# Order of the dense and gathered expert work: gathers paced, two steps of U products first, rows alternating

**Profile.** One profiled execution on the slowest core, in us unless ns is written; L12 is line 12 of the kernel. 1 busy time (PEld: TensorE's weight loads), 2 busy tenths in 40 slices (PEclk: granted clock), 3 DMA queues, 4 the chain that ended last, 5 costly groups with the idle time before them and its releaser, 6 DMA issues.

```text
span 2276.3 us, 28127 instructions
## 1 busy us (share of the span) xinstructions
PE 2034.5 (89%) x10160; PEld 1507.2 (66%) x10160; DVE 1490.6 (65%) x3140; ACT 470.5 (21%) x920; POOL 1128.5 (50%) x921
## 2 busy tenths in 40 slices
PE   5899999998798898878893799999999999999895
PEld 4788875776697785657782566666666666666563
DVE  2652013025572447583697999999999999987767
ACT  3122223122261321561330201010100001000000
POOL 3344432426301453232475276867676767675562
PEclk9999999998999999989997699999999999999898
DMA  9555312213501131100315399999999999999995
GB/s 244 167 172 186 111 37 102 93 54 133 191 21 28 52 104 37 56 1 29 138 38 195 129 410 414 413 414 413 413 413 414 412 411 409 414 405 414 413 413 236
DMA packets 127907, 520.75 MB, mean 229 GB/s; under 512 B 13969, under 2 KB 18497, under 8 KB 111041
## 3 DMA queue, kind: packets, MB, share of 16 engines
q0 software_dynamic: 73728, 268.47, 29.7%
q1 hardware_dynamic: 48096, 240.66, 28.6%
q10 hardware_dynamic: 5984, 10.44, 2.0%
HBM read 512.17 MB, written 7.34 MB: 228 GB/s over the span
## 4 chain that ended last, share of the span: by engine, by line
PE 34%; DVE 31%; DMA 18%; POOL 9%; issue 6%; ACT 2%; another core or an unknown queue 1%; SPq 0%; DVEq 0%; ACTq 0%; POOLq 0%; PEld 0%; PEldq 0%
PE ps L740 22%; DVE work L1848 6%; DVE tables L1848 5%; DMA ring<-in_peer_u,hT 5%; DMA ring<-in_peer_v,hT 5%; POOL work L2307 3%; POOL ring L2307 3%; DMA work<-in_peer_v,hT 3%; DVE ring L1806 2%; PE ps L768 2%; DMA ring<-in_ada_w 2%; POOL w_lo L2228 2%; PE ps L823 2%; DVE ring L1824 1%; DMA work<-in_peer_u,hT 1%
## 5 line engine op out<-in xcount | busy, mean ns | idle before, releaser
L2228 POOL TENSOR_TENSOR w_lo<-ring,w_hi 128x1024 fp32r<-128x1024 f32 (+2 forms) x132 | 311.8, 2370 | 495.7 <-ACT w_hi L1924 469.1
L1056 PE MATMUL ps<-work,tmp 128*128 128x512 f32 x1024 | 468.6, 612 | 23.6 <-DVE tmp L1868 23.6
L1045 PE MATMUL ps<-hT,work 128*128 128x256 f32 x2048 | 456.7, 381 | 6.0 <-DMA work<-in_u_steps 6.0
L1045 PEld LDWEIGHTS ps<-hT,work 128*128 128x128 f32 x2048 | 391.7, 191 | 87.0 <-issue 34.2
L1056 PEld LDWEIGHTS ps<-work,tmp 128*128 128x128 f32 x1024 | 195.6, 196 | 250.3 <-issue 249.8
L2307 POOL DMA_INDIRECT ring<-in_peer_u,hT x136 | 182.8, 1344 | 105.4 <-DVE hT L1824 48.3
L1924 ACT ACTIVATE w_hi<-ring 128x1024 fp32r<-128x1024 f32 (+2 forms) x132 | 136.7, 1041 | 460.4 <-PE ps L740 329.3
L740 PE MATMUL ps<-w_hi,x_hi 128*128 128x512 f32 (+2 forms) x544 | 210.7, 387 | 23.4 <-DVE work L1264 8.8
L2307 POOL DMA_INDIRECT ring<-in_peer_v,hT x138 | 177.1, 1283 | 99.0 <-issue 35.3
L740 PE MATMUL ps<-w_lo,x_hi 128*128 128x512 f32 (+2 forms) x544 | 209.0, 384 | 0.0
L2307 POOL DMA_INDIRECT work<-in_peer_v,hT x118 | 151.8, 1286 | 84.3 <-issue 29.9
(11 more groups left out here) (340 smaller groups left out, 3418.0 us busy)
## 6 DMA issues: line engine op xcount, KB each, us to landing
work<-in_u_steps SPq DMA_DIRECT2D x64, 1024.0 KB
work<-in_peer_v SPq DMA_DIRECT2D x64, 1024.0 KB
ring<-in_a_w_in SPq DMA_DIRECT2D x48, 512.0 KB, 4.1
ring<-in_ada_w SPq DMA_DIRECT2D x48, 512.0 KB, 4.9
ring<-in_a_w_out SPq DMA_DIRECT2D x16, 512.0 KB, 3.6
ring<-in_b_w_in SPq DMA_DIRECT2D x16, 512.0 KB, 5.1
ring<-in_peer_w_q SPq DMA_DIRECT2D x16, 512.0 KB, 3.9
ring<-in_c_in SPq DMA_DIRECT2D x12, 512.0 KB, 3.9
```

The lines of the kernel that those rows point to most:

```text
L1045: mm = pe.matmul(ps[:, 4 + s, j * DT:(j + 1) * DT], u_ring[:, s, j, k, :], hT[:, k, GATHERED * P:T], start=(k == 0), stop=(k == KD - 1))
L1056: mm = pe.matmul(ps[:, 2 * t + half, :], tmp[:, s, j * DT + t * P:j * DT + (t + 1) * P], v_ring[:, s, j, half * BANK:(half + 1) * BANK], s ...
L2228: pool.tensor_tensor(w_lo[q % NPIECE][:, 0:n], ring[:, at:at + n], w_hi[q % NPIECE][:, 0:n], ALU.subtract).then_inc(w_split, 1)
```

**Timings so far.**

| what | value |
|---|---|
| median of the runs | 2268.29 us |
| profiled execution: its own time | 2278.08 us |
| its span | 2276.3 us |
| PE, DVE, ACT, POOL busy | 89%, 65%, 21%, 50% |
| mean granted TensorE clock | 0.947 |
| DMA volume | 520.75 MB, of which gathers 268.47 MB |
| one U or V step | 1024.0 KB, 64 of each |
| DMA in the slices 24 to 39 of 40 | 405 to 414 GB/s (the last slice 236) |

**Computes.**

```python
eidx = jnp.take_along_axis(cidx, fpos, axis=-1).reshape(C, PEER_HEADS * PEER_TOPK)
g = jax.nn.softmax(fv, axis=-1).reshape(C, PEER_HEADS * PEER_TOPK)
u = u_tab[eidx]
a = jax.nn.gelu(jnp.einsum('ted,td->te', u, hb).astype(jnp.float32), approximate=False)
coef = (g * a).astype(hb.dtype)
vv = v_tab[eidx]
return jnp.einsum('te,ted->td', coef, vv)
```

**Patch.** The first 15 gathers wait one by one for the one-hots of the first spread, where only one had waited. The four products that zeroed PSUM go, and the first V product starts the sums itself. U products run two steps ahead of the V products, the first two ahead of the spread, and so do the first two gelus. U loads are asked for in another order. Gathered V rows alternate between the two tiles, and each waits for the one before the last instead of the last; both tiles are put out at the end.

```diff
         wide_iota = consts[:, 0:NKEYS * TWIN // 2].bitcast(F16).rearrange("p (i t) -> p i t", t=TWIN)
         hot_i = [twins(ring[:, 8192 + b * 1024:8192 + (b + 1) * 1024]) for b in range(2)]
         hot_j = [[twins(v) for v in vs] for vs in ((ysum[:, 0:256], ysum[:, 256:512]), (spare[:, 0:256], spare[:, 256:512]))]
-        g_rest = tmp[:, 0, 0:DT]
+        g_rest = spare[:, 0:DT]
         experts = [ring[:, r * D:(r + 1) * D] for r in range(NRING)] + [W(9216 + r * D, D) for r in range(NEXPERTS - NRING)]
 
 
...
             sp.wait_ge(routed, 2)
             for n in range(2):
                 load_v(n, n)
-            with sp.Fori(1, STEPS // 2) as turn:
+            for n in range(2):
+                sp.wait_ge(u_done, n + 1)
+                load_u(n + 2, n)
+            with sp.Fori(1, STEPS // 2 - 1) as turn:
                 for b in range(2):
                     n = turn * 2 + b
-                    sp.wait_ge(u_done, n - 1)
-                    load_u(n, b)
-                    sp.wait_ge(v_done, n + 1)
+                    sp.wait_ge(v_done, n - 1)
                     load_v(n, b)
+                    sp.wait_ge(u_done, n + 1)
+                    load_u(n + 2, b)
+            for n in range(STEPS - 2, STEPS):
+                sp.wait_ge(v_done, n - 1)
+                load_v(n, n % 2)
             for t in range(NT):
                 sp.wait_ge(out_ready, t + 1)
                 sp.dma_start(out[t * P:(t + 1) * P, :], xres[:, t, :]).then_inc(stored, 16)
...
                                        hT[:, k, GATHERED * P:T], start=(k == 0), stop=(k == KD - 1))
                 mm.then_inc(u_done, 1)
 
-            def dense_v(n, s, load, last=False):
+            def dense_v(n, s, load, first=False, last=False):
 
                 pe.wait_ge(v_loaded[s], load)
                 pe.wait_ge(dense_coef, n + 1)
...
                             mm = pe.matmul(ps[:, 2 * t + half, :],
                                            tmp[:, s, j * DT + t * P:j * DT + (t + 1) * P],
                                            v_ring[:, s, j, half * BANK:(half + 1) * BANK],
-                                           start=False, stop=last and j == PAIR - 1, skip_group_check=True)
+                                           start=first and j == 0, stop=last and j == PAIR - 1, skip_group_check=True)
                 mm.then_inc(v_done, 1)
 
 
-            drained(pe, "pqT", 2 * PEER_H - 1)
-            dense_u(0, 16)
+            for n, before in enumerate((("pqT", 2 * PEER_H - 1), ("peer_s", 2 * PEER_H - 2))):
+                assert jobs(*before)[0] == 4 + n
+                drained(pe, *before)
+                dense_u(n, 16)
 
             pe.wait_ge(picked, 2 * PEER_H - 1)
             for i in range(3):
...
             for b in range(NB):
                 last = max(j for j in jobs.number.values() if j % NB == b)
                 pe.wait_ge(bank_free[b], last // NB + 1)
-            pe.wait_ge(y_zero, GATHERED)
-            for b in range(2 * DENSE):
-                pe.matmul(ps[:, b, :], r_y[0][:, 0:P], r_y[0][:, 0:BANK], start=True, stop=True)
-
             pe.sem_inc(spread_summed, 2)
-            pe.sem_inc(v_done, 2)
             with pe.Fori(0, RSTEPS // 2) as turn:
                 for s in range(2):
                     spread_gates(turn * 2 + s, s)
+            for n in range(2):
+                spread_gates(n + RSTEPS, n)
+                dense_v(n, n, 16, first=n == 0)
+                dense_u(n, 32)
             for q in range(REGIONS):
-                with pe.Fori(0, RSTEPS // 2 - (q == REGIONS - 1)) as turn:
+                with pe.Fori(q == 0, RSTEPS // 2 - (q == REGIONS - 1)) as turn:
                     for s in range(2):
                         n = turn * 2 + (q * RSTEPS + s)
-                        pe.wait_ge(dense_gelu, n + 1)
-                        dense_u(1 - s, (turn + (q * RSTEPS // 2 + s)) * 16 + 16)
                         if q + 1 < REGIONS:
                             spread_gates(n + RSTEPS, s)
                         dense_v(n, s, (turn + q * RSTEPS // 2) * 16 + 16)
-            pe.wait_ge(dense_gelu, STEPS - 1)
-            dense_u(1, STEPS // 2 * 16)
+                        dense_u(s, (turn + q * RSTEPS // 2) * 16 + 32)
             for n in (STEPS - 2, STEPS - 1):
-                dense_v(n, n % 2, STEPS // 2 * 16, n == STEPS - 1)
+                dense_v(n, n % 2, STEPS // 2 * 16, last=n == STEPS - 1)
 
         @block.vector
         def _(dve):
...
             def gather_v(h, block):
 
                 for r in range(BLOCK):
-                    u, k = block * BLOCK // TOPK, block * BLOCK % TOPK + r
+                    k, u = divmod(block * BLOCK + r, GATHERED)
                     n = (h * HEAD_STEPS + U_STEPS + block) * BLOCK + r
                     e = n % NEXPERTS
                     dve.wait_ge(g_loaded[e], 16 * (n // NEXPERTS + 1))
-                    dve.wait_ge(g_used, n)
+                    dve.wait_ge(g_used, n + 1 - GATHERED)
                     dve.scalar_tensor_tensor(r_y[u], experts[e], r_coef[:, h, u, k:k + 1], r_y[u],
                                              ALU.mult, ALU.add).then_inc(g_used, 1)
 
...
                 h, s, region = n // HEAD_STEPS, n % HEAD_STEPS, n // RSTEPS
                 if n % RSTEPS == 0:
                     dve.wait_ge(spread_kept, (region + 1) * RSTEPS + 2)
-                dve.wait_ge(dense_gelu, n + 2)
+                dve.wait_ge(dense_gelu, n + 1)
                 gated = tmp[:, n % 2, :].rearrange("p (j b t) -> p j b t", b=RSTEPS, t=BATCH)
                 gate = grid[:, n % RSTEPS] if region % 2 == 0 else grid[:, :, n % RSTEPS]
                 dve.tensor_tensor(gated, gated, gate.rearrange("p b j t -> p j b t"), ALU.mult).then_inc(dense_coef, 1)
...
                 if s == U_STEPS - 1:
                     dve.wait_ge(g_used, (n + 1) * BLOCK)
                     dve.sem_inc(a_ready, 1)
-                if n == STEPS - 2:
-                    gathered_out(0, (n - 1) * BLOCK + BLOCK)
-            gathered_out(1, STEPS * BLOCK)
-
-            dve.wait_ge(v_done, STEPS + 2)
+            for u in range(GATHERED):
+                gathered_out(u, STEPS * BLOCK - GATHERED + u + 1)
+
+            dve.wait_ge(v_done, STEPS)
             for t in range(DENSE):
                 for half in range(2):
                     i = 2 * t + half
...
                 act.activation(dst, ps[:, 6 + s, :].rearrange("p (t n j) -> p n j t", n=RSTEPS, j=PAIR), ACT.Copy,
                                scale=1.0 / GATE_SCALE).then_inc(spread_kept, 1)
 
+            def gelu(n):
+
+                act.wait_ge(u_done, n + 1)
+                if n >= 2:
+                    act.wait_ge(v_done, n - 1)
+                act.activation(tmp[:, n % 2, :], ps[:, 4 + n % 2, :], ACT.Gelu).then_inc(dense_gelu, 1)
+
             act.sem_inc(spread_kept, 2)
-            act.sem_inc(dense_gelu, 1)
+            for n in range(2):
+                gelu(n)
             for m in range(RSTEPS):
                 keep_gates(0, m)
 
...
                                    accum_out=e_sum[:, h, u:u + 1]).then_inc(late_exp, 1)
 
             for n in range(STEPS):
-                h, s, b = n // HEAD_STEPS, n % HEAD_STEPS, n % 2
-                act.wait_ge(u_done, n + 1)
-                act.wait_ge(v_done, n + 1)
-                act.activation(tmp[:, b, :], ps[:, 4 + b, :], ACT.Gelu).then_inc(dense_gelu, 1)
+                h, s = n // HEAD_STEPS, n % HEAD_STEPS
+                if n >= 2:
+                    gelu(n)
                 if s == U_STEPS:
                     act.wait_ge(a_ready, h + 1)
                     act.activation(r_coef[:, h].rearrange("p u k -> p (u k)"), r_a[:, h].rearrange("p u k -> p (u k)"),
...
                 for phase, table in enumerate((ins["peer_u"], ins["peer_v"])):
                     for k in range(HEAD_SLOTS):
                         slot = (2 * h + phase) * HEAD_SLOTS + k
-                        if slot == NRING:
-                            pool.wait_ge(hot_ready, 1)
+                        u, at = (k // TOPK, k % TOPK) if phase == 0 else (k % GATHERED, k // GATHERED)
+                        if 0 < slot < NEXPERTS:
+                            pool.wait_ge(hot_ready, slot)
                         if slot >= NEXPERTS:
                             pool.wait_ge(g_used, slot - NEXPERTS + 1)
                         pool.indirect_dma_start(
                             experts[slot % NEXPERTS], None, table,
-                            bass.IndirectOffsetOnAxis(ap=eidx[:, h, k // TOPK, k % TOPK:k % TOPK + 1], axis=0)
+                            bass.IndirectOffsetOnAxis(ap=eidx[:, h, u, at:at + 1], axis=0)
                         ).then_inc(g_loaded[slot % NEXPERTS], 16)
 
 
```

**Estimate beforehand.** The prediction took the last stage to be bound by DMA, full at 414 GB/s. Its terms, 9.5 + 2.5 + 1 + 1.5 = 14.5 us, came off 2268.3 us to give 2253.8, predicted as 2254 us, between 2247 and 2264.

**After the run.** The edit hardly moved the run time (-0.27%).

The changed kernel takes 2263.42 us (median of 11 runs, 2258.7 to 2266.21) against 2269.08 us for the kernel before in its comparison (11 runs, 2264.38 to 2274.84): a ratio of 0.9973, 95% interval 0.9963 to 0.9983, or 3.9 to 8.4 us less. The profiled execution took 2263.91 us, its span 2262.0 us. It lies on the median of its kernel; that of the kernel before (2278.08 us) lay 9.0 us above its own, and above all 70 timed executions of that kernel on record (60 in the three comparisons, 10 when it was run once more), of which the longest took 2276.84 us.

The account below looks back on a forecast made before the run.

Parts of the forecast that it names:

- The 11 us that the forecast built on: Two waits of 4.60 and 6.41 us among the first one-hots, together 11.0 us, of which 9.5 were expected to go.
- the last stage is bound by DMA and its bytes are the same: Last stage: 16 DMA engines full at 414 GB/s, bytes unchanged, so time is won only before or behind the full stretch.
- two waits of 4.60 and 6.41 us among the first one-hots would mostly go, 9.5 us: Before the steps: without the zeroing and with the gathers spread out, nearly all of 11.0 us goes, put at 9.5 us.
- the burst of gathers and the zeroing products make these waits: First one-hots: the waits fall where zeroing products hold TensorE and the burst of gathers fills the DMA.
- The first gelu and U product taken off the start of the steps: Start of the first step: moving this work away lets the first V load go out sooner, put at 1 us.
- One more 1 MB load in the idle DMA, 2.5 us: Before the spread: the second U product frees its buffer early, so 1 MB moves into idle DMA, 2.5 us at 414 GB/s.
- The V rows closer together, 1.5 us: At the end: waiting for the row before the last saves some 0.1 us on each of the last 15, 1.5 us.

**Why the prediction was wrong in size, and what the change brought.**

The kernel became faster, as forecast, but by 5.7 us (3.9 to 8.4) where 14.5 was forecast, and 2263.4 us against 2254. The main cause of what was measured is that small waits around the steps went: 1.6 us behind the four zeroing products, 1.9 us behind the first gelu, and about 3 us in the distance between the last gathered V rows. The 11 us that the forecast built on were not there to be won in an ordinary execution.

These pieces are read from profiles, each of one execution; the times show only the whole. Two of them were put back one at a time and came back (the products and the rows); the gelu was not.

- **That the last stage is bound by DMA and its bytes are the same** held. In all eight profiles the stretch from 1310 to 2200 us ran at 412 or 413 GB/s. One GB/s is 2 us over this stretch, so a difference of that size inside it isn't excluded; the gains that could be named lie ahead of it and behind it. The Trainium skill (Trainium Kernel Development and Optimization, Key Constraints) says that transfers asked for from different engines run on the same 16 DMA engines and interleave; the trace agrees: the dense loads and the gathers together make the 414 GB/s.
- **That two waits of 4.60 and 6.41 us among the first one-hots would mostly go, 9.5 us** is the step that failed. They stood in one profile of the kernel before, and the forecast took them for part of every execution. Profiled again, unchanged, the same kernel had one wait of 1.5 us in their place, and the stretch from the first large one-hot to the first gate product took 39.3 us instead of 49.95. Of the 9.5 us the zeroing products' 1.6 us were left. The sign was in sight: the profiled execution took 2278.1 us, 9.8 us over the median of the first three runs, almost the sum of the two waits. A wait of a profiled execution that explains why it was slower than the others can't be won from the others too.
- **That the burst of gathers and the zeroing products make these waits** fell as well, for ordinary executions. The burst and the products were there, unchanged, when the kernel before was profiled again, and the waits of 4.60 and 6.41 us were not. Pacing put alone into the kernel before left it at a ratio of 1.0003 (0.9992 to 1.0013), and the changed kernel without the pacing took 0.9964 of the time before (0.9951 to 0.9977), if anything less than with it. The products can't explain the second wait either: in that profile they ended at 1239.6 us, and it began at 1244.95. What held TensorE's small products in that one execution, and whether the burst had a part in it, stays open: 0.4 to 1.1 us passed between groups of four or five with no release that the profile shows, and it did not come again in seven further profiles.
- **The zeroing products** are worth 1.6 us. With them alone put back into the changed kernel, the third one-hot starts 3.72 us behind the second instead of 2.14, and the first gate product comes 37.4 us behind the first one-hot instead of 35.8. The kernel took 0.9979 of the time before instead of 0.9973, a difference that the intervals don't resolve.
- **The first gelu and U product taken off the start of the steps**, so that the first V load goes out sooner, were put at 1 us. Up to the first gate product they gave 1.9 us. The last of the first sixteen large one-hots starts 5.65 us before the first gate product in the second profile of before (1269.48 to 1275.13) and 3.70 us in the changed kernel (1272.88 to 1276.58). The distance is 5.65 to 5.66 us in all three profiles without the early gelu and 3.69 to 3.72 in all five with it, though no run put the gelu alone back. The first V load of the steps goes out 12.2 to 13.5 us behind the gate product instead of 14.1 to 14.8; what this brings at the end wasn't isolated. ScalarE's timeline of the kernel before, in its second profile, shows what lay ahead of the gate product, a table load and the gelu behind the last kept gates:

```profile
1272.49 0.60 ACT L2154 ACTIVATE work<-ps 128x512 f32<-128x512 f32 x1 [1.54 <-PE ps L1036]
1273.11 1.28 ACT L2173 ACT_TABLE_LOAD   x1
1274.40 0.60 ACT L2173 ACTIVATE tmp<-ps 128x512 f32<-128x512 f32 x1
```

  In the changed kernel both are done before the spread, while ScalarE has nothing else to do:

```profile
1228.26 1.28 ACT L2165 ACT_TABLE_LOAD   x1
1229.55 1.09 ACT L2165 ACTIVATE tmp<-ps 128x512 f32<-128x512 f32 x2
```

- **One more 1 MB load in the idle DMA, 2.5 us**: the load went out before the spread, as forecast, and the megabyte moved (242 GB/s instead of 221 over 50 us), but it gave about 0.7 us. With this load alone held back the DMA ran dry 2.0 us later, and the end came 0.7 us later than the mean of three profiles with the early load: the changed kernel, the one without pacing, and the one with the zeroing products back (987.0 against 986.3 us from the first gate product). That is within their spread of 1.4 us, and the ratio moved by 0.0003, with intervals of 0.2% and more, so the times neither show nor exclude the 2.5 us. The forecast took the last byte for the end. The end is VectorE's work on the last gathered rows, behind the landing of a gathered V transfer, and the earlier megabyte is one of the dense stream. The chain of waits of the changed kernel shows the transfer, and VectorE works on for 25 us behind it:

```profile
2214.50 22.08 DMA work<-in_peer_v,hT
2236.58 0.03 issue
2236.60 0.10 DVE work L1852
```

  That this is why the megabyte isn't paid out is read from the profiles and not isolated.
- **The V rows closer together, 1.5 us**: the mechanism held, the size was too small. The forecast was 0.1 us on each of fifteen rows. Behind the last transfer the rows start 1.19 to 1.20 us apart instead of 1.38, nearly 0.19 us each, or 2.8 us on fifteen rows as an estimate from these distances. With the rows as before in the changed kernel the time from the first gate product to the end is 3.2 us longer (989.5 against 986.3 us), 1.9 to 2.8 us of it behind the last transfer. The medians don't resolve it (0.9974 against 0.9973). How much of it is the relaxed wait and how much the change of target tile wasn't tried.

By the profiles the pieces add up to 1.6 + 1.9 us ahead of the first gate product and 990.5 - 986.3 = 4.2 us behind it (the mean of the second profile of before and of the one with pacing alone against that of three changed ones), 7.7 us in all. The measured interval of 3.9 to 8.4 us holds this, its middle lies under it. The difference may be scatter, which isn't shown: the first U loads go out anywhere from 1196.0 to 1202.9 us, in code that no kernel of this study changes, and such a shift of up to 6.9 us is larger than the whole gain.

**What to carry to other kernels.**

Before a wait goes into a sum, compare the profiled execution's own time with the median of the runs; where it is slower by about the wait, take the wait for an accident of that execution until a second profile shows it again. Size the gain by the distances between marks that repeat from profile to profile (here 35.8 to 35.9 us from one-hot to gate product in four profiles) rather than by spans, whose scatter comes from elsewhere. And where a stage is bound by DMA but ends in an engine's work on the last arrivals, ask of a transfer that is moved ahead whether it belongs to the stream that ends last.

**What the runs showed of the hardware.**

- In one execution the same program, unchanged, took 10.6 us more for a stretch than the 39.3 us of another, in gaps between TensorE's instructions for which the profile names no release.
- VectorE's rows that wait for the last row, on one tile, started 1.38 us apart. Rows that wait for the one before the last, on two tiles in turn, started 1.19 to 1.20 us apart with no transfers in flight, and mostly 1.27 to 1.29 while they still ran. The Trainium skill (VectorE: DVE Perf Modes, The DRAIN you can't avoid) states that for a chain of copies a semaphore after each operation cost nothing extra. No run here times such a chain, and as the wait and the target changed together, the price of the wait alone isn't shown either.
- GpSimd took 1.84 us for a gather's instruction while VectorE's one-hots ran without a gap, and 0.94 us for most of them while VectorE waited, in two executions of the same program. The spans of GpSimd in a profile are rough.
